# Dot products that read h from PSUM in part of each block, a ring of twelve rows, and one key tile

### What does this kernel compute?

```python
def peer_ffn(h, w_q, sub_keys, u, v):          # blocks of 128 tokens
    def block(xb):
        ...                                     # product keys: eidx, g = 8 x 16 experts and weights a token
        u_sel = jnp.take(u, eidx, axis=0)       # 128 tokens x 128 rows of 1024 floats
        act = jax.nn.gelu(jnp.einsum('thkd,td->thk', u_sel, xb).astype(jnp.float32), approximate=False) * g
        v_sel = jnp.take(v, eidx, axis=0)
        return jnp.einsum('thk,thkd->td', act.astype(v.dtype), v_sel)
```

### What was edited?

- The dot product of a `u` row reads h from TB (PSUM banks 6 and 7) in place of `h2c` (SBUF) in three periods of the mixing that is woven in: before stage 12; in stages 39 to 115, where the block selects (blocks with more than 2 blocks of keys); and from stage 163 on. For the last block, which has no mixing beside it, all its dots do. ScalarE copies h into TB at the start of each period; TensorE waits for the last dot of a period before it writes these banks again.
- The keys of the two key heads lie in the two halves of the partitions of one tile `kT`, where two tiles `k0T` and `k1T` held each twice. Query heads are reordered to fit, one of the key transposes falls away, and the rotation works on 20 heads of 64 columns in place of 22.
- The 4 KB per partition that this frees go to a twelfth ring row; the first 48 gathers go round six rows in place of four.
- The `sem_inc` that took the wait for the buffer ahead of every gather is taken out, so that the wait stands at the gather itself.

```diff
-RING = 11
+RING = 12
-FIRST_ROW, FEW_ROWS = 7, 4
+FIRST_ROW, FEW_ROWS = 6, 6
+def period(nb, stage):
+
+    if nb == 0 or stage < 12:
+        return 0
+    if nb > SHORT and 39 <= stage < 116:
+        return 1
+    return 2 if stage >= 163 else None
+
+
+def rows_by(steps, nb, which):
+
+    return max(n + 1 for kind, _, n, stage in steps if kind == "u" and period(nb, stage) == which)
...
-        KV = sb("KV", 4 * SEQ)
-        k0T, k1T, kiT = (KV[:, i * SEQ:(i + 1) * SEQ] for i in range(3))
-        vv = grid(KV[:, 3 * SEQ:4 * SEQ], NB)
+        KV = sb("KV", 3 * SEQ)
+        kT, kiT = KV[:, 0:SEQ], KV[:, SEQ:2 * SEQ]
+        vv = grid(KV[:, 2 * SEQ:3 * SEQ], NB)
...
@@ GpSimd, room(g)
                         dot.wait(pool, b, n + 1)
                     else:
                         vused.wait(pool, b, n // 2 + 1)
-                    pool.sem_inc(s_room, 1)
...
@@ ScalarE, project
-                sc.copy(raw[:, 0:512], bank(2))
+                sc.copy(raw[:, 0:512].rearrange("p (i a d) -> p a i d", a=2, d=HD),
+                        bank(2).rearrange("p (a i d) -> p a i d", a=2, d=HD))
...
-                for i, kT in enumerate((k0T, k1T, kiT)):
-                    last = sc.copy(grid(kT, NB)[:, b, :], bank(4)[:, i * P:(i + 1) * P])
+                for i, keys in enumerate((kT, kiT)):
+                    last = sc.copy(grid(keys, NB)[:, b, :], bank(4)[:, i * P:(i + 1) * P])
...
@@ ScalarE, mixing and experts
+                if nb > SHORT:
+                    yield 38.5
+                    relu.wait(act, b, HEADS)
+                    dot.wait(act, b - 1, 1)
+                    sc.copy(TB, h2c).then_inc(h2wide.sem, 1)
...
+                yield 162
+                s2.wait(act, b, 2)
+                dot.wait(act, b - 1, 1)
+                sc.copy(TB, h2c).then_inc(h2wide.sem, 1)
...
+                prep.wait(act, b, 1)
+                dot.wait(act, b, 0)
+                if b == 0:
+                    act.wait_ge(s_dta, 6)
+                sc.copy(TB, h2n if b else h2c).then_inc(h2wide.sem, 1)
...
@@ TensorE, mixing
                     ghr.wait(pe, b, g + 1)
+                    if g == 0:
+                        dot.wait(pe, b - 1, rows_by(PLANS[b - 1], nb, 0))
...
-                    half = slice(h % 2 * HD, h % 2 * HD + HD)
-                    kT = (k0T, k1T)[h // 4]
+                    half = slice(h // 4 * HD, h // 4 * HD + HD)
                     for part in wide_steps:
-                        last = te.matmul(SB[:, part], qT[half, h // 2, :], kT[half, part], start=True, stop=True)
+                        last = te.matmul(SB[:, part], qT[half, h % 4, :], kT[half, part], start=True, stop=True)
...
+                if nb > SHORT:
+                    yield 117
+                    dot.wait(pe, b - 1, rows_by(PLANS[b - 1], nb, 1))
...
@@ VectorE
-                heads = 14 if few_keys(b) else 22
+                heads = 12 if few_keys(b) else 20
...
-            def dot_row(b, n):
+            def dot_row(b, n, which=None):
                 sem, value, buf = landed("u", b, n)
                 vec.wait_ge(sem, value)
-                ve.tensor_tensor_reduce(buf, buf, h2c, 1.0, 0.0, ALU.mult, ALU.add,
+                if which is not None:
+                    h2wide.wait(vec, b, min(which, 1) + 1 if b == 0 else which + 1)
+                ve.tensor_tensor_reduce(buf, buf, h2c if which is None else TB, 1.0, 0.0, ALU.mult, ALU.add,
                                         dots[:, n:n + 1]).then_inc(dot.sem, 1)
...
-                        dot_row(b, n)
+                        dot_row(b, n, period(0 if b == NB - 1 else b + 2, stage))
```

More of the change, by code:

```diff
@@ L337, in hybrid_block @@
         late_acc = [B2, h2c, B2, h2c]
-        keys_raw = grid(KV[:, 3072:4096], HEADS)
+        keys_raw = grid(KV[:, 2048:3072], HEADS)
         cosT, sinT = diags[:, 0:256], diags[:, 256:512]
@@ L344, in hybrid_block @@
         stag = ring[:, D:D + 2560]
-        raw = ring[:, 3584:4992]
-        rot = ring[:, 4992:6400]
+        raw = ring[:, 3584:4864]
+        rot = ring[:, 4864:6144]
         rtmp = mix[:, 0:704]
-        kv4 = grid(KV, 4)
-        eqT = grid(kv4[:, 0, 512:1024], 4)
-        ezs, eat, essd = (kv4[:, i, 512:1024] for i in (1, 2, 3))
+        kv3 = grid(KV, 3)
+        eqT = grid(kv3[:, 0, 512:1024], 4)
+        ezs = kv3[:, 1, 512:1024]
+        eat, essd = ring[:, 11264:11776], ring[:, 11776:12288]
         eSC, exdt, exw = P2, P2[:, 0:512], P2[:, 512:1024]
@@ L357, in hybrid_block @@
         extok, esmall = ring[:, 10496:11008], ring[:, 11008:11056]
-        emixT, eotmp = kv4[:, 0:2, 512:1024], kv4[:, 2:4, 512:1024]
+        emixT, eotmp = kv3[:, 0:2, 512:1024], grid(ring[:, 11264:12288], 2)
         wbuf = [ring[:, 8448 + i * D:8448 + (i + 1) * D] for i in range(2)]
@@ L556, in hybrid_block @@
         s_gain2 = sem("post_ffn_gain_in")
+        h2wide = sig("h2_in_psum", (2,) + (3,) * (NB - 2) + (1,))
         e_win = [sem(f"early_chunk_in{i}") for i in range(2)]
@@ L910, in project @@
                 a_proj.wait(act, b, 2)
-                sc.copy(raw[:, 0:512], bank(2))
+                sc.copy(raw[:, 0:512].rearrange("p (i a d) -> p a i d", a=2, d=HD),
+                        bank(2).rearrange("p (a i d) -> p a i d", a=2, d=HD))
                 weave.upto(10 * b + 1)
                 a_proj.wait(act, b, 3)
-                kk = bank(3)[:, 0:128].rearrange("p (g d) -> p g d", g=2)
-                for twice in range(2):
-                    sc.copy(raw[:, 512:768].rearrange("p (g t d) -> p g t d", g=2, t=2)[:, :, twice, :], kk)
+                sc.copy(raw[:, 512:640], bank(3)[:, 0:128])
                 if not few_keys(b):
-                    sc.copy(raw[:, 896:1152], bank(3)[:, 256:512])
+                    sc.copy(raw[:, 768:1024], bank(3)[:, 256:512])
                 sc.copy(vv[:, b, :], bank(3)[:, 128:256])
@@ L922, in project @@
                 if not few_keys(b):
-                    sc.copy(raw[:, 1152:1408], bank(4)[:, 0:256])
+                    sc.copy(raw[:, 1024:1280], bank(4)[:, 0:256])
                 for twice in range(2):
-                    sc.copy(raw[:, 768 + 64 * twice:832 + 64 * twice], bank(4)[:, 256:320])
+                    sc.copy(raw[:, 640 + 64 * twice:704 + 64 * twice], bank(4)[:, 256:320])
                 sc.copy(grid(dtwi, NB)[:, b, :], bank(4)[:, 320:336]).then_inc(a_raw.sem, 1)
@@ L1125, in early @@
                 for h in range(HEADS):
-                    half = slice(h % 2 * HD, h % 2 * HD + HD)
-                    at = h % 2 * 4 + h // 2
-                    last = te.matmul(pair[:, at * P:(at + 1) * P], eqT[half, h // 2, :], (k0T, k1T)[h // 4][half, 0:P],
+                    half = slice(h // 4 * HD, h // 4 * HD + HD)
+                    last = te.matmul(pair[:, h * P:(h + 1) * P], eqT[half, h % 4, :], kT[half, 0:P],
                                      start=True, stop=True)
@@ L1154, in early @@
                 for h in range(HEADS):
-                    at = h % 2 * 4 + h // 2
-                    last = te.matmul(pair[:, at * HD:(at + 1) * HD], grid(ePT, HEADS)[:, at, :],
+                    last = te.matmul(pair[:, h * HD:(h + 1) * HD], grid(ePT, HEADS)[:, h, :],
                                      vv[:, 0, h // 4 * HD:(h // 4 + 1) * HD], start=True, stop=True)
@@ L1262, in project @@
                 if not few_keys(b):
-                    turn(bank(3), rot[:, 896:1408], 4)
-                turn(bank(4), rot[:, 512:896], 3).then_inc(a_rps.sem, 1)
+                    turn(bank(3), rot[:, 768:1280], 4)
+                turn(bank(4), rot[:, 512:768], 2).then_inc(a_rps.sem, 1)
             pe.wait_ge(s_mod, 1)
@@ L1740, in early @@
                 vec.wait_ge(e_av, 1)
[L1741 to L1745, removed]
+                ve.tensor_tensor(grid(eat, HEADS), grid(pair[:, 0:512], HEADS), over_last(rsums, HD), ALU.mult)\
+                    .then_inc(e_attn, 1)
                 add_late(2, 3, 4)
```

### Where does the old version spend its time?

The page is one execution under the profiler, slowest core; times in us unless marked ns, Lnnn a source line. Parts: engine busy times, 40 slices in busy tenths (PEclk is TensorE's granted clock), DMA queues, the critical chain, the costliest instruction groups (busy, mean ns, idle before and its releaser), DMA issues.

```text
span 3692.7 us, 39821 instructions
## 1 busy us (share of the span) xinstructions
PE 2463.4 (67%) x13292; PEld 1110.6 (30%) x13292; DVE 2453.6 (66%) x5312; ACT 762.5 (21%) x1916; POOL 2368.6 (64%) x2146
## 2 busy tenths in 40 slices
PE   7889936756575658655865677566866677655556
PEld 4665622312141214221431224121432134311111
DVE  2632655677667796779577876879587876744441
ACT  1211102212221212122221222121211222111111
POOL 1000146777777777777677766777587766777775
PEclk9999966887687877778776777887687866877788
DMA  7432288898989998999899988999799996999998
GB/s 269 155 130 75 79 318 331 308 368 324 347 297 368 354 383 320 345 362 376 291 335 345 346 329 287 352 341 354 263 331 348 354 336 237 351 362 408 382 408 334
DMA packets 328279, 1163.60 MB, mean 315 GB/s; under 512 B 38021, under 2 KB 46213, under 8 KB 326153
## 3 DMA queue, kind: packets, MB, share of 16 engines
q0 software_dynamic: 299008, 1088.06, 79.7%
q1 hardware_dynamic: 29066, 72.98, 5.5%
HBM read 1147.54 MB, written 13.37 MB: 314 GB/s over the span
## 4 chain that ended last, share of the span: by engine, by line
PE 31%; DMA 18%; DVE 17%; issue 17%; POOL 13%; ACT 4%; POOLq 0%; ACTq 0%; DVEq 0%
POOL ring L777 13%; DMA ring<-in_peer_v,idxv 11%; PE ps L1420 10%; DMA ring<-in_peer_u,idxu 6%; DVE ring L1687 6%; PE ps L1240 4%; PE ps L1355 3%; PE ps L1382 3%; PE ps L1341 3%; PE ps L1079 2%; DVE W L1885 2%; DVE mx L1882 2%; PE ps L1249 1%; PE ps L1394 1%; ACT W L999 1%
## 5 line engine op out<-in xcount | busy, mean ns | idle before, releaser
L1420 PE MATMUL ps<-ring,diags 64*64 64x512 f32 x8192 | 1375.5, 804 | 991.7 <-DMA ring<-in_peer_v,idxv 807.0
L1687 DVE CUSTOM_DVE_ANT_0 ring<-ring,HX 128x1024 f32<-128x1024 f32 x1024 | 1238.3, 1222 | 568.4 <-DMA ring<-in_peer_u,idxu 561.3
L777 POOL DMA_INDIRECT ring<-in_peer_u,idxu x1024 | 1166.7, 1139 | 482.1 <-issue 284.4
L777 POOL DMA_INDIRECT ring<-in_peer_v,idxv x1024 | 1163.1, 1136 | 380.5 <-issue 277.6
L1420 PEld LDWEIGHTS ps<-ring,diags 64*64 64x64 f32 x8192 | 369.1, 168 | 1917.1 <-issue 1525.4
L1059 ACT ACTIVATE diags<-ident,wgt 128x64 f32<-128x64 f32 x1024 | 283.3, 338 | 752.0 <-PE ps L1420 744.2
L1240 PE MATMUL ps<-W,ring 128*128 128x512 f32 (+4 forms) x640 | 211.5, 485 | 10.1 <-ACT ring L843 9.9
L1882 DVE MAX8 mx<-W 128x8 f32<-128x384 f32 (+5 forms) x192 | 171.2, 892 | 2.9
L1885 DVE MATCH_REPLACE8 W<-mx,W 128x384 f32<-128x384 f32 (+5 forms) x192 | 168.1, 875 | 0.0
L738 POOL DMA_DIRECT2D HX<-in_x x7 | 3.7, 532 | 249.1 <-DVE HX L1555 249.1
L1901 DVE CUSTOM_DVE_ANT_0 W<-ps,W 128x256 f32<-128x256 f32 (+6 forms) x56 | 46.1, 824 | 166.4 <-PE ps L1341 166.0
(11 more groups left out here) (380 smaller groups left out, 2210.0 us busy)
## 6 DMA issues: line engine op xcount, KB each, us to landing
ring<-in_w_ada SPq DMA_DIRECT2D x32, 512.0 KB, 4.3
ring<-in_peer_u,idxu POOLq DMA_INDIRECT x1024
ring<-in_peer_v,idxv POOLq DMA_INDIRECT x1024
spill<-ring SPq DMA_DIRECT2D x7, 1280.0 KB, 4.5
ring<-in_w_ada SPq DMA_DIRECT2D x8, 1024.0 KB, 5.4
W<-spill SPq DMA_DIRECT2D x14, 512.0 KB, 5.3
W<-in_w_in SPq DMA_DIRECT2D x3, 2048.0 KB, 14.6
HX<-in_x POOLq DMA_DIRECT2D x9, 512.0 KB, 4.6
```

The source lines that it names most:

```text
L777: pool.indirect_dma_start(out=buf, out_offset=None, in_=table[0], in_offset=bass.IndirectOffsetOnAxis(ap=index[:, n:n + 1], axis=0)).then_ ...
L1420: last = te.matmul(dst[outs, cols], diag[(n + m) % GR][half, :], bufs[m][half, cols], start=(n == 0), stop=(n == SLOTS - 2))
L1687: ve.tensor_tensor_reduce(buf, buf, h2c, 1.0, 0.0, ALU.mult, ALU.add, dots[:, n:n + 1]).then_inc(dot.sem, 1)
```

### What were the times without the change?

| | before |
|---|---|
| median of 3 runs | 3677.67 us (3676.65 to 3693.65) |
| profiled execution | 3694.42 us, span 3692.7 us |
| TensorE, share busy | 67% (2463.4 us) |
| VectorE, share busy | 66% (2453.6 us) |
| GpSimd, share busy | 64% (2368.6 us) |
| ScalarE, share busy | 21% (762.5 us) |
| DMA queue of the gathers (software_dynamic) | 1088.06 MB, 79.7% of 16 engines |
| mean granted TensorE clock | 0.791 |

### What happened to the run time?

Change in run time: -3.5%.

The changed kernel took 3556.14 us (median of 4 runs, 3540.75 to 3569.14), beside 3677.16 us for the kernel before (median of 4 runs), which is 121 us less. The ratio on record is 0.9648, with a 95% interval of 0.9617 to 0.9679; the plain quotient of the two medians, 0.967, lies inside it. The profiled execution took 3540.75 us, with a span of 3539.0 us; the mean granted TensorE clock was 0.826 where it had been 0.791.

What follows compares the result with a forecast made beforehand. GpSimd was taken to set the loop's pace, with the DMA full in the last block. From 3677.7 us, 145 + 30 - 70 + 5 - 10 = 100 us came off, giving about 3575 us, between 3500 and 3655.

Steps and rivals of the forecast that it cites:

- GpSimd sets the pace in the loop: Loop: a gather per 1.63 us with mixing, DMA 0.90 busy; in the last block one per 1.27 us, DMA full.
- Long gathers are those that start just behind a dot with two SBUF inputs: Loop gathers: VectorE keeps GpSimd off its port; own cost about 0.95 us, mean 1.14, one 0.05 us behind a dot 1.98.
- Three quarters of the excess belong to the dots, and half of them move: 145 us of GpSimd time: Loop gathers: of 384 us excess, 290 go to dots; about half the dots fall into the three periods, saving some 145.
- The dots get no slower with a PSUM operand: VectorE dots: the same operation with a PSUM operand takes 1224 ns, against 1222.
- Faster gathers run into other waits and give back about 70 us: Loop: faster gathers meet the remaining ring waits and the DMA's 1.27 us pace, losing about 70 us.
- The twelfth row brings 30 us: Ring waits, 209 us on TensorE and 82 on the dots: a twelfth row might take 30 us of them.
- The removed semaphore step brings nothing: Before each gather: no gain, as the gap was 0.31 us without the step and 0.30 with it.
- The first phase gives 5 us; copies and waits cost 10: Shorter rotation and fewer key copies in the first phase give 5 us; PSUM copies and new waits cost about 10.
- my sum: For this run: 3677 us, less 5 for the first phase, plus 10 for copies and waits, about 3680 us.
- the operand's term: Loop: dots reading h from PSUM in the three periods take some 145 us off GpSimd's time.
- give-backs: Loop: about 70 us lost again as faster gathers run into the other ring waits and the DMA's pace.
- The strongest way to the other side: Period ends: new waits delay mixing, each block some 20 us late, about 3720 us; slower by over 0.5% had chance 0.04.

### Why was the prediction right, and which of its terms were off?

The main cause of the 121 us is one operand. VectorE's dot products with both inputs in SBUF hold up the gathers that GpSimd issues, and those with h in PSUM do not. With nothing changed but that operand, h from SBUF again, the kernel takes 3655.64 us in place of 3556.14 and its ratio to the kernel before goes from 0.9648 to 0.991, about three quarters of the whole gain. The gathers' busy time on GpSimd goes from 2150 back to 2324 us.

The prediction was 3575 us, between 3500 and 3655; measured were 3556. The runs named below put one part of the change back in the changed kernel, or three at once where it is said. Its steps:

- *GpSimd sets the pace in the loop.* Right where mixing runs beside the expert layer: there the operand brought 95 us. The last block, without mixing, stood in the prediction as the stretch in which the DMA is full and sets a pace of 1.27 us a gather. That reading stays open, because a gather that nothing holds costs GpSimd 0.945 us and a gap of 0.30, which is 1.25 us, and the two paces cannot be told apart by the rows. The block gained 5 us although every one of its 128 dots reads PSUM, first of all because there was little to gain: with h from SBUF, 14.5 of the 389 us of excess lay in it. The 245 gathers of the mixing stretch were all instructions of GpSimd; 243 were gathers, one per 1.65 us and not 1.63, which changes nothing.
- *Long gathers are those that start just behind a dot with two SBUF inputs.* Right, and shown within one trace: of the gathers that began during such a dot 364 took 1.42 us on average, and 468 that began during a dot with h in PSUM took 0.947, which is what a gather takes by itself. The gap behind a gather stayed at 0.30 us either way. The gather reads its row numbers (`idxu`, `idxv`) from SBUF. The Trainium skill has a rule for this in "SBUF — State Buffer", section "Who interferes with whom": a VectorE instruction with two SBUF inputs contends with a GpSimd instruction that reads SBUF, and one with at most one SBUF input does not, outside the 2-port modes. The traces agree with that rule for the issue of an indirect DMA too, at 1.42 us against 0.947.
- *Three quarters of the excess belong to the dots, and half of them move: 145 us of GpSimd time.* The mechanism was right and the size low: 174 us. Before the change, gathers that began during a dot held 356 of 394 us, nine tenths and not three quarters. Half of the dots was right, 539 of 1,024, but 128 of them lie in the last block, where they took off 13.5 us; the other 411 took off 161.
- *The dots get no slower with a PSUM operand.* Right: 1215 ns against 1222.
- *Faster gathers run into other waits and give back about 70 us.* The size was right: beside the 174 us saved, waits grew by 95 us and gaps shrank by 17. What they ran into was named only in part. I had the other waits for the ring and the DMA's pace; the growth was 63 us of waits for dots to free rows, which are waits for the ring, and 29 us for the next block's routing, which I did not have. Both hang on VectorE, which is busy 328 of 400 us in a stretch with mixing. The DMA share there stayed at 0.91.
- *The twelfth row brings 30 us.* With eleven rows in the loop the kernel took 3572.78 us, 17 us more by the medians and about 21 by the ratios (0.9705 against 0.9648), with overlapping intervals; GpSimd's waits for rows were 56 us longer. The order of size is right; an exact value is not shown.
- *The removed semaphore step brings nothing.* With it put back the kernel took 3567.68 us, ratio 0.9671 (0.9608 to 0.9734) against 0.9648, and the gap between gathers stayed 0.30 us. The time is not told apart from no change. GpSimd's waits for rows were 38 us longer, though, which the prediction's look at the gap alone could not show.
- *The first phase gives 5 us; copies and waits cost 10.* This was the step that failed in kind. The first phase did not get shorter: GpSimd copies the first indices 440.3 us into the run before and 442.1 after. What did give time at the start of the loop were the six rows for the first 48 gathers, which the prediction passed over: with four rows the 49th gather started 112 us after the first, with six 90 us. With h from SBUF, eleven rows in the loop and the semaphore step all back together, and six early rows kept, the kernel took 3675.18 us, ratio 0.9978 (0.995 to 1.0006). The remainder lies between no effect and a gain of 0.5%, where my sum had a loss of 5 us, and how it splits between early rows, copies and waits is not shown. The 21 copies into PSUM took ScalarE 1.0 us each, and VectorE waited 5 us for them in all.

So the forecast was 19 us too slow: the operand's term was too small by about 29 us and the early rows were left out, against give-backs that came out somewhat larger and a ring row that seems to have brought somewhat less. That the errors partly cancelled is luck; the cause and the order of its size were not. The strongest way to the other side, new waits of TensorE and VectorE that delay mixing, did not come: with those waits kept and the three other parts undone, the kernel was no slower than the one before (ratio 0.9978), the changed kernel's trace shows no wait of TensorE for a dot, and VectorE's waits for the copies come to 5 us.

### What carries over to other kernels?

Where GpSimd issues the DMAs and its issue sets the pace, look at how long one issue takes while VectorE runs, and put one of VectorE's two inputs into PSUM when it is the same for many instructions and banks stand free. Count such a saving only where the issues are in fact held, and add up their excess by stage and not over the whole run: here the last block had a quarter of the moved dots and a thirteenth of what they saved. Then take off what the next busiest engine claims: 174 us on GpSimd became 99 us of time, because GpSimd's waits, nearly all of them for VectorE, grew by 95 us. When rows or buffers of a short phase are changed on the side, cost that phase by itself; here the 49th gather came 22 us sooner, more than either of the terms of 5 and 10 us that I had written down for the rest.

### What did the runs show of the hardware?

- How long a gather is held depends on when it starts within the dot. In the changed kernel, gathers that began in the first 0.1 us of a dot with two SBUF inputs took 1.93 us on average (80 of them), those 0.5 to 0.6 us into it 1.47 us, 0.8 to 0.9 us into it 1.18 us, and from 1.0 us on 0.98 to 0.99 us, hardly more than one that meets nothing. By these figures the gather waits for the rest of the dot, but for its last 0.2 us, and then takes its full 0.945 us. None of the 364 took longer than 2.0 us, so none was held by two dots in a row. With h in PSUM the average was 0.94 to 0.97 us at every offset.
- When such dots follow each other without a gap, the gathers can fall into step with them: one gather per two dots, as from 1402.40 to 1404.69 us, 2.29 us apart, where free gathers are 1.25 us apart. The spacing of the starts shows the delay as well as the durations do, which matters since the Trainium skill ("Perfetto Trace Analysis", section "GPSIMD Engine Instruction") advises to time GpSimd by the spacing of starts rather than by reported durations; here the two agree, since the gap of 0.30 us is the same behind a gather of 1.98 us and one of 0.94.
- A copy on GpSimd is held in the same way: the copy of 128 x 128 indices that opens the last block began 0.26 us into a dot in the kernel with h from SBUF and took 1.11 us; in the changed kernel it began 0.25 us into a dot that reads PSUM and took 0.29.
- The mean granted clock of TensorE was 0.826 in the changed kernel, 0.809 with h from SBUF and 0.791 before. That its matmuls on gathered rows went from 804 to 761 ns goes with it; why the clock was granted, and what it was worth, was not tried.
